# First attention: the maxima of unit i are placed ahead of the reciprocal and the mix of unit i - 1 on VectorE

### What is the reference?

```python
def diff_attend(q, k, v, lam):
    s = jnp.einsum('bqhcd,bkhcd->bchqk', q, k).astype(jnp.float32) * DIFF_SCALE
    p = jax.nn.softmax(s, axis=-1)
    p = p[:, 0] - lam * p[:, 1]
    return jnp.einsum('bhqk,bkhe->bqhe', p.astype(v.dtype), v)

def mla_attend(q_nope, q_rope, k_nope, k_rope, v):
    s = (jnp.einsum('bqhd,bkhd->bhqk', q_nope, k_nope)
         + jnp.einsum('bqhr,bkr->bhqk', q_rope, k_rope)).astype(jnp.float32) * MLA_SCALE
    p = jax.nn.softmax(s, axis=-1)
    return jnp.einsum('bhqk,bkhe->bqhe', p.astype(v.dtype), v)
...
x = x + ga * merge_heads(o_diff, o_mla, subln_w[l], lam_init, w_out[l])
x = x + gf * moe(hf, router_w[l], router_b[l], w1[l], b1[l], w2[l], b2[l])
```

### Which lines change?

On VectorE, the reciprocal and (for a d unit) the factor and the mix of a unit leave the score step, where they stood right behind its own maxima, and go into the turn step of the same unit. By the order of the steps that is behind the maxima of the next unit. The lists of the other engines stay as they are.

```diff
@@ -1111,14 +1111,12 @@
                     for c in range(2 if kind == "d" else 1):
                         b = take(dve, f"s{u}_{c}")
                         step(V.tensor_reduce(psum_sum[:, u, c:c + 1], b[:], AX, ALU.max, negate=True), "neg_max")
-                elif what == "turn":
-                    continue
-                else:
+                elif what == "value":
                     b = take(dve, f"av{u}")
                     at = h * P + (0 if kind == "d" else 512)
                     step(V.tensor_scalar(o[:, t, at:at + P], b[:, 0:P], psum_sum[:, u, 4:5], None, ALU.mult),
                          tile=f"av{u}")
-                if what == "score":
+                if what == "turn":
 
                     last = f"s{u}_1" if kind == "d" else f"s{u}_0"
                     wait_read(dve, f"s{u}_0")
```

### What does the profiler show before the change?

The page is one execution under the profiler, slowest core; times in us unless marked ns, Lnnn a source line. Parts: engine busy times, 40 slices in busy tenths (PEclk is TensorE's granted clock), DMA queues, the critical chain, the costliest instruction groups (busy, mean ns, idle before and its releaser), DMA issues.

```text
span 1596.0 us, 18351 instructions
## 1 busy us (share of the span) xinstructions
PE 1472.8 (92%) x6832; PEld 764.0 (48%) x6832; DVE 489.0 (31%) x896; ACT 302.4 (19%) x445; POOL 15.6 (1%) x34
## 2 busy tenths in 40 slices
PE   4997987999999999999999999999999778899996
PEld 2764455433333333333333333333333567799985
DVE  1645434112112112112112111111211546655564
ACT  3414222101101101101001001001001344444441
POOL 1000001000000000000000000000000000000000
PEclk8999897999999999999999999999999877899998
DMA  9217905999999999999999999999999431465520
GB/s 375 100 49 316 416 7 188 366 419 417 416 419 417 415 421 417 415 421 416 415 420 416 416 420 416 414 421 411 408 420 348 158 130 38 164 195 185 185 106 27
DMA packets 106650, 499.62 MB, mean 313 GB/s; under 512 B 9272, under 2 KB 25688, under 8 KB 70736
## 3 DMA queue, kind: packets, MB, share of 16 engines
q1 hardware_dynamic: 103504, 492.86, 77.4%
q0 software_dynamic: 1648, 5.04, 1.0%
q10 hardware_dynamic: 1456, 1.16, 0.2%
HBM read 497.98 MB, written 1.05 MB: 313 GB/s over the span
## 4 chain that ended last, share of the span: by engine, by line
PE 70%; DMA 17%; DVE 7%; ACT 3%; issue 2%; SPq 1%; ACTq 0%; PEldq 0%; DVEq 0%
PE bank L1383 25%; PE bank L531 18%; DMA ring<-in_w 15%; PE bank L568 14%; PE bank L519 4%; PE bank L540 4%; PE bank L577 2%; DMA ring<-in_w_ada 2%; PE bank L588 1%; DVE w_lo L408 1%; ACT xn L602 1%; ACT xn L823 1%; ACT dq L615 1%; PE bank L1679 0%; ACT w_hi L401 0%
## 5 line engine op out<-in xcount | busy, mean ns | idle before, releaser
L531 PE MATMUL bank<-ring,xn 128*64 128x512 f32 x2048 | 480.7, 627 | 21.6 <-DMA ring<-in_w 20.1
L531 PEld LDWEIGHTS bank<-ring,xn 128*64 128x64 f32 x2048 | 154.7, 144 | 347.1 <-issue 347.1
L568 PE MATMUL bank<-ring,dq 128*64 128x512 f32 x1024 | 226.8, 595 | 9.2 <-ACT dq L615 9.2
L639 DVE TENSOR_SCALAR mrows<-bank 128x512 f32<-128x512 f32 x32 | 20.6, 686 | 500.2 <-PE bank L531 500.2
L610 ACT ACTIVATE sq<-mrows 128x512 f32<-128x512 f32 x32 | 19.6, 630 | 813.0 <-DVE mrows L639 813.0
L568 PEld LDWEIGHTS bank<-ring,dq 128*64 128x64 f32 x1024 | 70.6, 137 | 153.1 <-issue 140.1
L408 DVE TENSOR_TENSOR w_lo<-ring,w_hi 128x2048 fp32r<-128x2048 f32 (+1 forms) x48 | 103.2, 2158 | 42.7 <-ACT w_hi L401 42.4
L662 DVE TENSOR_TENSOR dk<-bank,bc 128x512 f32<-128x512 f32 x32 | 22.1, 691 | 269.0 <-PE bank L568 269.0
L401 ACT ACTIVATE w_hi<-ring 128x2048 fp32r<-128x2048 f32 (+1 forms) x48 | 85.9, 1802 | 33.7 <-PE bank L1383 33.6
L1383 PE MATMUL bank<-x_hi,w_hi 128*128 128x256 f32 x256 | 73.2, 286 | 1.8 <-DVE h_lo L1261 1.8
L1383 PE MATMUL bank<-h_lo,w_hi 128*128 128x256 f32 x256 | 73.1, 285 | 0.0
(11 more groups left out here) (331 smaller groups left out, 1485.2 us busy)
## 6 DMA issues: line engine op xcount, KB each, us to landing
ring<-in_w SPq DMA_DIRECT2D x384, 1024.0 KB, 19.6
ring<-in_w_ff SPq DMA_DIRECT2D x32, 1024.0 KB, 5.3
ring<-in_w_ada SPq DMA_DIRECT2D x24, 1024.0 KB, 17.1
ring<-in_w_out SPq DMA_DIRECT2D x8, 1024.0 KB, 8.5
ring<-in_w_in SPq DMA_DIRECT2D x8, 992.0 KB, 26.6
ring<-in_w_in SPq DMA_DIRECT2D x8, 640.0 KB, 12.2
ring<-in_w_ple_gate SPq DMA_DIRECT2D x4, 1024.0 KB, 4.8
xc<-in_ctx SPq DMA_DIRECT2D x1, 1024.0 KB, 5.0
```

The lines of the kernel that those rows point to most:

```text
L531: m = pe.matmul(banks[bank_no][mine(i), :], gathered[:, k, mine(i)], ring[:, pair_slot(2 * k + i), q * 512:(q + 1) * 512], start=k == 0, s ...
L568: m = pe.matmul(banks[OUT_BANKS[c]][mine(i), :], actT[:, k, mine(i)], w[:, kk, c * 512:(c + 1) * 512], start=k == 0, stop=k == KD - 1, ski ...
L639: dve.tensor_scalar(gs[:, half * 512:half * 512 + 512], banks[GATE_BANKS[half]][:], LIMIT, None, ALU.min)\
```

### How long did it take before?

| | kernel before |
|---|---|
| timed runs, us | 1600.18 (1595.45 to 1604.42) |
| span of the profiled execution, us | 1596.0 |
| busy TensorE / VectorE / ScalarE, share of the span | 92% / 31% / 19% |
| 135 to 155 us (d units): busy TensorE / VectorE / ScalarE, us; granted clock | 11.05 / 12.28 / 11.45; 0.91 |
| 180 to 188 us (d units): the same | 5.94 / 5.29 / 4.31; 0.77 |
| 188 to 202 us (m units): the same | 14.00 / 5.35 / 5.50; 1.00 |
| the four score matmul instructions of a d unit at 180.14 us | 1.20 us |

### What happened to the run time?

Change in run time: +1.8%.

The kernel after takes 1628.28 us (median of 4 runs, 1623.25 to 1634.7) against 1602.3 us for the kernel before beside it: ratio 1.0183, 95% interval 1.0156 to 1.021. That is about 29 us by the ratio; the two medians lie 26.0 us apart. The direction was forecast; the time lies above the forecast range of 1608 to 1624. The profiled execution after is the longest of its four (1634.7 us), so sums over its trace lie above the differences of the medians.

A forecast was written before the change was run, and what follows sets the result against it. The prediction took a loop through all engines, not one engine's work, to bound the first attention. Its terms summed to about 13 us, with perhaps 3 more for a lower TensorE clock, giving 1616 us, range 1608 to 1624.

The forecast's parts named there:

- The direction: Whole kernel: slower by about one per cent, chance 0.84; within half a per cent 0.12, faster 0.04.
- the 1.16 us wait for the exponentials: VectorE in each differential unit: the wait before the reciprocal, 1.16 us, goes, but the same turn is tied more tightly.
- an m unit takes 1.1 us more at full clock: Second kind of unit: TensorE idles about 1.1 us more per unit, waiting for maximum, reciprocal and hand-over.
- a d unit takes 4.9 us instead of 4.2: Differential unit: maxima, reciprocal to mix, transposition, values and first score matmul follow in turn, 0.7 us more per unit.
- a low clock adds 3 us: Attention: a lower TensorE clock in a less busy stretch (0.77 from 180 to 188 us) may add 3 us.
- the first unit gives back 2.4 us: Start of the attention: the first unit gives back 2.4 us.
- the modulation matmuls start 3 us later: TensorE: the modulation matmuls after value 3 start 3 us later.
- the step to the second kind costs 2 us more: Passage from differential units to the second kind of unit: costs another 2 us.
- VectorE's norm of the heads absorbs some 2 us: Two stretches where the norm of the first heads holds VectorE up absorb some 2 us of the delay.
- all of it reaches the end: After the attention: expert weights wait behind it with a full ring, so the delay reaches the kernel's end.
- the sum without the clock: First attention: the listed gains and losses add to about 13 us, before 3 us for a lower TensorE clock.
- The forecast's way to the other side: Eight units: the removed wait counts whole, 8 x 1.16 us, TensorE catches up elsewhere, giving 1591 us; faster had chance 0.04.

### Why the prediction had the direction right and the size wrong

The main cause of the slowdown is the order of TensorE's list together with the new order of VectorE's. TensorE takes its matmuls in the order score i, turn i - 1, value i - 2. With reciprocal and mix of unit i - 1 moved behind the maxima of unit i, the turn waits for VectorE, and the values and the next scores, which need no mix, wait behind the turn; VectorE's next maxima need those scores. With TensorE's list alone put in the order score i + 1, value i - 2, turn i - 1, the changed kernel took 1596.23 us against 1597.64 for the kernel before, where it had been 1.83% slower. The same list on the kernel before gave 1596.41 us, no measurable difference. So the loss is not in VectorE's order as such. With the d units alone changed the kernel was 21 us slower, with the m units alone 6 us.

The prediction's points follow one by one. Two changed kernels stand beside the kernel after: one with spare transpositions ahead of each turn, in TensorE's gaps (12 in a d unit, 4 in an m unit; 1617.38 us), and the one with TensorE's list put in the order scores, values, turn. The stretches, in us of the profiled executions, go from VectorE's first maxima of one unit to those of another (the last one to the first copy of the mixed heads) and are differences of start times:

| stretch | before | after | after, TensorE's gaps filled | after, TensorE: scores, values, turn |
|---|---|---|---|---|
| unit 0 to 2 | 8.82 | 7.63 | 8.19 | 5.04 |
| unit 2 to 5 (d) | 12.62 | 22.30 | 16.26 | 11.80 |
| unit 5 to 6, modulation matmuls between | 23.77 | 28.30 | 28.92 | 29.14 |
| unit 6 to 8 | 9.07 | 14.50 | 13.32 | 6.92 |
| unit 8 to 11 (m) | 10.19 | 15.94 | 14.59 | 10.32 |
| unit 11 to the copy | 23.67 | 34.35 | 26.07 | 26.67 |
| sum | 88.14 | 123.02 | 107.35 | 89.89 |

- That the 1.16 us wait for the exponentials vanishes and a longer wait through TensorE takes its place: right. VectorE waits 2.99 and 1.65 us for TensorE in a d unit.
- That an m unit takes 1.1 us more at full clock: right, 4.51 us instead of 3.40, with 1.05 us of idle TensorE before the turn.
- That a d unit takes 4.9 us instead of 4.2: the first failed term. The sum counted about 0.6 us for the first of two score matmuls, as if VectorE could begin with the first tile. At full clock the four score instructions take 1.13 us, and the maxima begin 0.10 us after all four. The ring takes 5.42 us at full clock, 1.2 us more than before instead of 0.7; over six d steps that is 3 us. The Trainium skill, TensorEngine Tiling (Array Packing), under Tiling Modes, lists two independent tiles of 64 rows each; the trace agrees, as four instructions of 64 rows take 1.13 us here and two of an m unit take 1.12.
- That a low clock adds 3 us: the second failed term, and the larger one. The clock in the first d units fell from 0.92 to 0.68, and in the m units from 0.95 to 0.76. Turn, values and scores, 2.6 us of the ring at full clock, take 4.8 us at low clock, so a d unit takes 7.64 us. With the gaps filled by spare transpositions, the clock was 0.94 and 1.00 in those stretches and the slowdown 1.21% instead of 1.83%: the low clock cost about 10 us by the timed runs, 15.7 us between the profiled ones. Of the 15.7 us, 8.3 lie between unit 11 and the copy and 6.0 in the d units 2 to 5.
- That the first unit gives back 2.4 us: the first two units together gave 0.6 with the gaps filled (8.19 against 8.82), as the scores of unit 2 stand behind the first turn. With the scores ahead of the turn they gave 3.8 (5.04).
- That the modulation matmuls start 3 us later: about right. They started 1.12 us behind the maxima of unit 5 before the change, 5.00 us behind them after it and 4.20 us with the gaps filled, so 3.9 and 3.1 us later. The stretch became 4.5 us longer, and 5.2 with the gaps filled; there the last eight matmuls also waited 1.53 us for a weight to land, which the sum did not have.
- That the step to the second kind costs 2 us more: about right. From unit 7 to 9 it was 11.84 us with the gaps filled against 8.26 before, 3.6 more, of which 1.1 is the m unit's own.
- That VectorE's norm of the heads absorbs some 2 us: about right. The four m units after unit 11 would add 4.4 us, and that stretch grew by 2.4 with the gaps filled.
- That all of it reaches the end: right, 1373.5 us before and 1373.6 after from the copy to the end.

So the sum without the clock was 13 us, and 19.2 were measured with the gaps filled; about half of that miss is the scores of the d units, and the rest is spread over the other stretches, the first units and the late weight among them. The clock was put at 3 us and cost about 10. The prediction read 0.77 in one stretch of the kernel before, where it cost a d unit nothing (4.21 us from unit 6 to 7, as from 4 to 5 at a higher clock), since VectorE and ScalarE were the ones waited for and TensorE's slower work hid behind them. It did not price a ring whose TensorE part is waited for in full.

The forecast's way to the other side, eight waits of 1.16 us gained, needed TensorE's list to be free of the tie. Even then, at 3.08 us a d unit, the kernel came out only 1.4 us under the one before. The d units gained 4.6 us up to unit 5 and 2.2 from unit 6 to 8, but 5.4 us were lost in the stretch of the modulation matmuls and 3.0 from unit 11 to the copy. So in its profiled execution the whole stretch was 1.8 us longer than before (89.89 against 88.14), and where the 1.4 us of the timed runs come from stays open. The trace splits the 5.4 us: 3.2 are the later start, behind a turn that now waits for the maxima of unit 5 and the mix (4.33 us after those maxima instead of 1.12). Another 1.5 are the first 64 modulation matmuls, 8.92 us instead of 7.41 to the start of the next ones; the granted clock was 0.59 from 152 to 156 us, where they begin. The last 0.7 is a wait for a weight that had not landed.

### What carries over to other kernels?

In a pipeline in software, before an engine's step moves by one stage, check whether the lists of the engines behind it have to move too: what needs the late result should stand last in its stage, behind everything that doesn't. To price such a move, write down the closed ring from one unit to the next with all that each in-order list puts between, and add it up at both clocks of TensorE; the busy shares here (92% / 31% / 19% before, 91% / 30% / 19% after) said nothing about it. Work that was hidden at the lower clock is paid in full at that clock once it is in the ring.

### What did the runs show of the hardware?

TensorE's granted clock was at its lower level for most of the ring of the d units, where TensorE was idle for 2.81 us at a time from the second turn on (4.31 us ahead of the first), and busy for 17.44 of 33 us (mean granted clock 0.68); the same matmuls took 1.91 instead of 1.06 us (values) and 2.08 instead of 1.13 us (scores), which are the levels of 1.2 and 2.4 GHz. Adding 12 useless transpositions in each gap of a d unit (1.53 us) and 4 in that of an m unit (0.66 us) brought the mean clock to 0.94 and 1.00 there and made the kernel about 10 us faster. The Trainium skill, TensorE: Matmul & The Clock Gate, under "What's actually happening", says that the throttled state is the default and that activity releases it; the trace agrees, with 0.94 in the d units with the spare work and 0.68 without.

The runs of one kernel also spread, and the longer ones have the lower clock, in the main. The four runs of the changed kernel took 1634.7, 1632.01, 1623.25 and 1624.54 us, with a mean granted clock of 0.928, 0.931, 0.936 and 0.938 over the whole execution. With the m units alone changed, the five runs spread from 1599.26 us at a clock of 0.948 to 1610.2 us at 0.937; with the gaps filled they lay within 1617.08 to 1618.79 us.
